# Latent heads: the next head's projections in halves at fixed steps, the head norm and the turn later

**Profiler page.** How to read it: one execution, slowest core, us unless ns; L and a number is a source line. 1 busy time by engine, 2 the same in 40 slices (tenths; PEclk the granted TensorE clock), 3 DMA queues, 4 the chain that set the end, 5 groups by cost and what they waited for, 6 DMA issues and landing times.

```text
span 3314.7 us, 70169 instructions; the slowest of 8 cores (3298.7 to 3314.7 us)
## 1 busy us (share of the span) xinstructions
PE 2992.4 (90%) x26498; PEld 1772.3 (53%) x26768; DVE 1628.8 (49%) x4057; ACT 1997.4 (60%) x2676; POOL 329.4 (10%) x512
## 2 busy tenths in 40 slices
PE   4989999999899999999999998999998979799896
PEld 3545565545565564445656454555555645555463
DVE  2355555444455635265554535555546353535445
ACT  3537777652777794357778544777765454545453
POOL 0112000001400000131000011200000101010100
PEclk6999999999999999999999999999999989999897
DMA  9422222214211132412223041211017746554451
GB/s 205 58 37 26 25 25 42 51 26 71 38 18 18 16 52 40 69 16 25 25 25 53 17 70 25 23 12 16 14 52 151 110 64 91 83 68 95 43 98 51
DMA packets 285352, 169.81 MB, mean 51 GB/s; under 512 B 168544, under 2 KB 276320, under 8 KB 282976
## 3 DMA queue, kind: packets, MB, share of 16 engines
q0 software_dynamic: 228544, 99.11, 25.5%
q1 hardware_dynamic: 56480, 66.20, 6.4%
HBM read 230.81 MB, written 33.55 MB: 80 GB/s over the span
## 4 chain that ended last, share of the span: by engine, by line
PE 71%; DVE 11%; ACT 8%; issue 6%; DMA 3%; POOL 1%; SPq 0%; DVEq 0%; ACTq 0%; POOLq 0%
PE ps L611 33%; PE ps L986 16%; PE ps L949 10%; PE ps L872 9%; ACT arena L1128 7%; DVE arena L1536 3%; DVE arena L1549 2%; DMA wblk<-w_ada 1%; DMA arena<-dfts 1%; DVE mixT L1536 1%; DVE arena L1544 1%; POOL arena L2102 1%; DVE xT L1536 1%; PE ps L913 1%; DVE xT L1544 1%
## 5 line engine op out<-in xcount | busy, mean ns | idle before, releaser
L1128 ACT ACTIVATE arena<-ps 128x1024 bf16<-128x1024 f32 (+2 forms) x1430 | 1355.7, 1022 | 405.6 <-PE ps L949 370.4
L986 PE MATMUL ps<-arena 128*128 128x129 bf16 (+1 forms) x11232 | 864.2, 219 | 75.7 <-ACT arena L1128 28.3
L986 PEld LDWEIGHTS ps<-arena 128*128 128x128 bf16 x11232 | 618.9, 98 | 411.5 <-issue 406.7
L949 PE MATMUL ps<-arena 64*128 64x512 bf16 (+3 forms) x3168 | 554.7, 365 | 46.5 <-ACT arena L1128 36.1
L1536 DVE TENSOR_TENSOR arena<-arena 128x512 f32<-128x512 bf16 (+2 forms) x594 | 409.6, 693 | 114.0 <-ACT arena L1128 36.9
L872 PE MATMUL ps<-hT,wblk 128*128 128x512 bf16 x1398 | 353.0, 387 | 11.1 <-DVE mixT L1544 3.8
L1549 DVE COPY arena<-ps 128x387 f32<-128x387 f32 (+4 forms) x344 | 158.0, 502 | 360.0 <-PE ps L986 276.8
L611 PE MATMUL ps<-hT,wblk 128*128 128x512 bf16 x1253 | 285.5, 387 | 26.2 <-DVE arena L1536 10.0
L949 PEld LDWEIGHTS ps<-arena 64*128 64x128 bf16 x3168 | 144.0, 93 | 263.9 <-issue 153.0
L1549 DVE CAST arena<-ps 128x512 bf16<-128x512 f32 x176 | 121.7, 691 | 327.9 <-PE ps L872 164.4
L611 PE MATMUL ps<-wblk,hT 128*128 128x128 bf16 (+1 forms) x3584 | 274.0, 235 | 4.1 <-ACT ABm L1128 1.9
(11 more groups left out here) (129 smaller groups left out, 2532.2 us busy)
## 6 DMA issues: line engine op xcount, KB each, us to landing
wblk<-w_ada POOLq DMA_DIRECT2D x24, 1024.0 KB, 9.3
wblk<-w_in POOLq DMA_DIRECT2D x76, 256.0 KB, 6.5
arena<-dfts SPq DMA_DIRECT2D x16, 1024.0 KB, 7.3
wblk<-w_in POOLq DMA_DIRECT2D x12, 1024.0 KB, 10.3
wblk<-w_out POOLq DMA_DIRECT2D x10, 1024.0 KB, 8.5
arena<-xs SPq DMA_DIRECT2D x16, 512.0 KB, 9.7
mixT<-w_in POOLq DMA_DIRECT2D x20, 256.0 KB, 6.4
ys<-arena SPq DMA_DIRECT2D x8, 512.0 KB, 8.6
```

Of the source, the lines that this page charges most:

```text
L949: mm = pe.e.matmul(out=M.psum.ap[:, b0 + lane, col:col + n * 128], lhsT=KT[rows, j * 128:(j + 1) * 128], rhs=QT[rows, s.q0 + qt0 * 128:s.q ...
L986: mm = pe.e.matmul(out=acc, lhsT=et[:, lane, col + t * 128:col + (t + 1) * 128], rhs=vv, start=bank not in begun, stop=s.last, skip_group_ ...
L1128: return act.e.activation(**kw).then_inc(M.act_wrote.up(name), 1)
```

**Timings so far.**

| what | value |
| --- | --- |
| time, median of 3 runs | 3314.03 us (3312.6 to 3314.83) |
| span of the profiled execution | 3314.7 us |
| PE (TensorE) busy | 2992.4 us, 90% |
| ACT (ScalarE) busy | 1997.4 us, 60% |
| DVE (VectorE) busy | 1628.8 us, 49% |
| PE in 300 to 590 us (heads 0 to 2 of layer 0) | busy 275.18 of 290 us, granted clock 0.99 |
| ACT in the same stretch | busy 219.28 us |
| DVE COPY of accumulators (L1549), mean of one | 502 ns |
| DVE CAST of a projection (L1549), mean of one | 691 ns |

**Task.**

```python
h = rms_norm(x, norm_g) * (1.0 + scale) + shift
proj = h @ w_in                       # q, k, v of every head
k_all = concat([apply_rope(ka, cos_a, sin_a), cached keys])      # 2048 + 256 keys
v_all = concat([va, cached values])
# per head: two score maps of 64 channels each, one value of 128
s = einsum('bqhcd,bkhcd->bhcqk', apply_rope(qa, cos_a, sin_a), k_all) * scale
p = softmax(s); w = p[:, :, 0] - lam * p[:, :, 1]
oa = rms_norm(w @ v_all, diff_g) * (1.0 - lam_init)
mix = concat([oa, ob, oc]) * silu(z)
x = x + gate * (mix @ w_out)
```

**Modification.** For the latents, the projections of heads 1 to 3 are cut in two halves (4 of 8 matmuls for a query or key, two of four key tiles for a value), each at a fixed step of its block of 18. Before, whole units were spread evenly over the head. The modulations get fixed steps too. The logarithm of the head norm moves from 7 to 9 steps after a block's last step, the turn from 9 to 12.

```diff
             if s.last and s.h < 4:
-                turns.append((s.i + (9 if self.sample else 4), ("ta",) + s.job))
-                later = s.i + (7 if self.sample else 3)
+                turns.append((s.i + (12 if self.sample else 4), ("ta",) + s.job))
+                later = s.i + (9 if self.sample else 3)
...
+        def place_head(h, base):
+            at = {}
+            for b, places in enumerate(((4, 6, 8, 10, 13, 17), (1, 4, 6, 9, 13, 17), (1, 4, 6, 9, 13, 17), (0, 2, 4, 6, 8, 10))):
+                halves = [(u,) + p for u in (("q", h, b), ("k", h, b), ("v", h, b)) for p in self.parts_of(u)]
+                for place, part in zip(places, halves):
+                    at.setdefault(base + 18 * b + place, []).append(part)
+            at.setdefault(base + 54 + 14, []).append((("ck", h, 0), 0, 1, 1))
+            return at
+
+        def place_mods(units, base):
+            return {base + p: [(u, 0, 4, 4)] for p, u in zip((71,) if len(units) == 1 else (17, 35, 53, 62), units)}
...
             place(self.head_units(0) + mods[0:1], 0, nw - 3, nw - 3)
+            at = {}
             for h in range(1, 4):
-                place(self.head_units(h) + mods[h:h + 1], nw + (h - 1) * nd + 3, nd - 7, nw + h * nd - 4)
-            place(mods[4:], nw + 3 * nd + 2, 22, nw + 3 * nd + 24)
-            place([], nw + 3 * nd + 24, nd - 24, len(self.steps))
+                at.update(place_head(h, nw + (h - 1) * nd))
+                at.update(place_mods(mods[h:h + 1], nw + (h - 1) * nd))
+            at.update(place_mods(mods[4:], nw + 3 * nd))
+            for t, u in turns:
+                if u not in [d[1] for d in done] and t < len(self.steps):
+                    t -= u[0] == "tb"
+                    at.setdefault(t, []).append((u, 0, 1, 1))
+            for i in sorted(at):
+                for part in at[i]:
+                    put(self.steps[i], part)
...
+        if self.sample and 0 < u[1] < SIDE and u[0] in ("q", "k", "v"):
+            return [(0, 1, 2), (1, 2, 2)]
```

**Effect.** Run time stayed within half a per cent, down by 0.31%.

The changed kernel is a little faster: 0.9969 of the time before, 95% interval 0.9958 to 0.9981, which is 10.3 us of 3314.03 (executions of 3301.84 to 3307.54 us against 3312.6 to 3316.78 before). I had forecast it slower, 3327 us.

A forecast was written before the change was run, and what follows sets the result against it. TensorE was taken to bound the kernel while latent heads 0 to 2 run. The terms 39 + 12 + 4 - 36 gave 19 us slower, taken as 13 us for overlapping stalls: 3327 us, range 3298 to 3345.

The forecast's parts named there:

- The removed waits give 36 us: Latent heads 0 to 2: 9 of TensorE's 10.3 us of listed waits per layer go, 36 us in four layers.
- Why they went: Heads 0 to 2: turn at +12 finds the norm done, 0.86 us halves feed ScalarE, block-end halves cover the copies.
- The value waits for the turn, 39 us: Blocks 0 to 2: value's first half stalls 1.0 us (six) or 1.9 us (two), 9.8 us per layer, 39 in all.
- The other way that I had named: VectorE reaches the turn in time, most stalls shrink below 0.3 us, removed waits win: about 3292 us; faster 0.24.
- Block 3 adds 12 us, the extra boundaries 4 us: Block 3's query half waits for value's cast and copies, about 1 us a head; 144 boundaries at 0.03 us.

**Why the prediction was wrong.**

The prediction was 3327 us, 13 us slower; the kernel became 10.3 us faster. The cause of the measured gain is in two parts. In head 3 of each layer, where no projections of a next head run, the modulation projections moved to the ends of blocks (18 steps each); there they fill TensorE's wait for the accumulator copies, and head 3 became 5.9 us shorter in sum over the layers (290.7 to 284.8 us). In heads 0 to 2 a large gain and a large loss nearly cancel. The later logarithm and turn (the transposes of a finished block), together with fixed steps for the projections, save 40.9 us (1102.0 to 1061.1 us, measured with the first half of the value projection moved from step 13 to step 15 of its block). Putting that half at step 13, where it waits until VectorE has read the turn out of the PSUM bank that both use, takes 37.0 us back (1061.1 to 1098.1 us). That leaves 3.9 us.

- **"The removed waits give 36 us": right in kind, 8 us too small.** I took 9 of the 10.3 us of waits per layer that the profile listed for TensorE. With the value's wait taken away and the projections whole at fixed steps, heads 0 to 2 gained 43.8 us in four layers (1102.0 to 1058.2). The list was no upper bound, as it holds only the longer waits: in layer 1 it had 9.3 us where TensorE was idle for about 10.9 (275.00 less 264.06 busy; roughly, as some matmul records are missing).
- **Why they went: half right.** I gave the turn's wait on the norm a part of its own and laid the rest to halves that keep ScalarE fed. The later logarithm and turn alone, with whole projections spread as before, took 24.6 us off heads 0 to 2. In the list of one layer it was the waits on exponentials that fell (5.6 to 0.8 us), and hardly the turn's (2.4 to 2.0 us). The remaining 19.2 us (1077.4 to 1058.2) came with whole projections at fixed steps. Halves are worth nothing: with them heads 0 to 2 took 2.9 us more.
- **"The value waits for the turn, 39 us": right in mechanism, the close size partly luck.** Key, turn and value share one PSUM bank, and VectorE rotates the key before it takes the turn. I had the value start 4.84 us after the key is full; it was 4.64 us (388.63 to 393.27). The difference is a misread row: I took 0.37 us from the end of VectorE's reading to TensorE's start from a group with seven of its eight matmuls in the record, and in the changed kernel it is 0.15 us. So I gave stalls of 1.0 and 1.9 us, and they are 0.83 and 1.48 us, six and two of them in a layer. They are listed with 31.7 us in all and not 39; that moving the value's first half two steps later brought 37.0 us makes up for it, and where the 5 us between lie is not shown. TensorE's list for layer 1 had only 1.0 us left after the move. The other way that I had named, VectorE reaching the turn in time and stalls under 0.3 us, did not come. The Trainium skill (PSUM — Partial Sum Buffer, "Engine vs sequencer instructions") says that VectorE's queue is strict first in, first out. The trace agrees: the turn was ready at 390.02 us (389.64 plus 0.38) and VectorE began it at 392.38, when the rotation listed ahead of it was over at 392.46 (the two records overlap by 0.08 us).
- **"Block 3 adds 12 us, the extra boundaries 4 us": the term that was mis-sized most.** Block 3's first query half follows the value's second, and I put 1 us a head on the wait for the value's cast. The cast was over at 353.37 us and the query began at 353.73, after a listed wait of 0.54 us, and of 0.3 us where all four matmuls are in the record. The 0.03 us that I put on each of 144 more boundaries had no row behind it. Halves with all that they bring (block 3's wait, the boundaries, and the waits on ScalarE that they save) cost 2.9 us (1061.1 against 1058.2 us), where I had 16 us.
- **What the prediction left out: head 3.** It gave the modulation projections' new places no term. Each is 0.94 us of TensorE. Before, head 3 took 74.9, 72.2 and 72.3 us with four, two and two of them and 71.3 us with none in layer 3, so they cost 3.6, 0.9 and 1.0 us; after, 71.3, 71.2 and 71.0: nothing. With those at block ends moved four steps forward into the block, as far apart as before the move, head 3 took 73.6, 72.7 and 72.5 us again and the waits on the copies were back: it is the place and not the spacing. A block end is not the only free place: the one that stood at place 62, inside a block just behind ScalarE's work on the head norm, cost nothing either. With norm and turn later alone head 3 kept its length.

The sum was 39 + 12 + 4 - 36 = 19 us slower, shaded to 13. Measured, term by term: 37.0 for 39, 2.9 for 16, -43.8 for -36, and -5.9 for head 3, which had no term: -9.8 us. Three of the four errors are of 6 to 13 us and the fourth of 2 us, and all lean to slower, so together they turned the sign; the one large loss that I had seen was there as forecast.

Left open is which of the two shifts, of the logarithm or of the turn, does more, and how much is due to the projections that moved with them, as these were not tried apart; nor were fixed steps tried without the shifts. Fixed halves also leave the turn few free places, since it may not use the bank between two halves of one projection.

**What to carry to other kernels.**

Where several small units share one PSUM bank, lay out the reader's order as well as TensorE's: the wait before a unit is the sum of all that VectorE has listed ahead of the last reader of that bank, and it can be added up from the trace before (here 4.84 us forecast from the full key to the value's start, 4.64 measured). Count the matmuls of a row before you read a wait off it. A change that gains nearly nothing can hide a gain and a loss that are each far larger (here 40.9 and 37.0 us for a rest of 3.9); here one place number, 13 for 15, was worth 37 us. Put work of TensorE that depends on nothing at points where TensorE waits for a copy, or where the engine that it feeds has work in store, and look for a layer without that work as a control.

**What the runs showed of the hardware.**

- A 0.94 us group of modulation matmuls cost about 0.75 us four steps before a block's end, where it left ScalarE idle for 0.60 us. It cost nothing at the end, where TensorE otherwise waited 0.56 us for copies out of PSUM, and nothing behind the 0.55 us that ScalarE spends on the head norm.
- ScalarE needed no halved projections here: with whole ones of 1.9 us at fixed steps it idled 1.0 to 1.7 us behind each, and TensorE still waited only 2.3 us for it in three heads of 265 us.
- From the end of VectorE's reading of the shared PSUM bank to TensorE's next matmul into it, the changed kernel shows 0.15 us at each of the eight stalls of layer 0. The 0.35 us wait that the kernel before lists at 410.24 us belongs to a group that lacks one matmul record of eight.
